# A trunk's RWKV output projection: first two weight slabs made ready earlier, in other buffers, and half row tiles put between the links of the last inversion

### What is the reference?

```python
def step(state, inp):
    r_t, w_t, k_t, v_t, kk_t, b_t = inp
    sa = jnp.einsum('bhij,bhj->bhi', state, -kk_t)
    state = (state * w_t[:, :, None, :] + sa[..., None] * b_t[:, :, None, :]
             + v_t[..., None] * k_t[:, :, None, :])
    y = jnp.einsum('bhij,bhj->bhi', state, r_t)
    return state, y
...
y = ((y - mean) * lax.rsqrt(var + GN_EPS)).reshape(B, S, D)
y = (y * gn_g.astype(jnp.float32) + gn_b.astype(jnp.float32)).astype(x.dtype)
bonus = (jnp.sum(rh * kh * r_k, axis=-1, keepdims=True) * vh).reshape(B, S, D)
return ((y + bonus) * g) @ w_o, v_first
```

### What was edited?

Slabs 0 and 1 of the projection are rounded (ScalarE) and their low parts taken (VectorE, before GpSimd) inside the last iteration; slabs 1 and 2 are loaded into the buffers of `k_a` and `r_k`, so that their loads do not wait for the last y but one. The first two left operands are begun there too. Row tiles of token tile 1 are put as halves around the corner of the inverse, turns of y are moved, and ScalarE's order is changed in the last iteration and in the last step.

```diff
-        out_hi = (spare_turned[:, 0, :], spare[:, 0, :], spare[:, 1, :], spare_kk[:])
-        out_lo = (spare[:, 2, :], spare[:, 3, :], spare_turned[:, 1, :], spare_k_k[:])
+        out_hi = (spare[:, 0, :], spare[:, 2, :], spare_kk[:], spare_turned[:, 0, :])
+        out_lo = (spare[:, 1, :], spare[:, 3, :], spare_k_k[:], spare_turned[:, 1, :])
+        out_raw = (raw[:, 0, :], k_a[:], r_k[:], raw[:, 3, :])
...
-        TURN_BANK = (2, 2, 3, 3, 4, 4, 6, 7)
+        TURN_BANK = (2, 1, 3, 4, 4, 4, 6, 7)
...
             def low_out(j):
+                pool.wait_ge(w_lo_ready, first_slab["rw_out"] + j)
                 pool.wait_ge(w_hi_ready, first_slab["rw_out"] + j + 1)
...
-            low_out(0)
-            low_out(1)
+            low_out(2)
             finish(Step(STEPS - 2))
-            low_out(2)
             low_out(3)
...
+            def last_iteration(q, s, before):
+                copy_diagonal(q)
+                copy_xa(s)
+                round_out(0)
+                turned_y(0, 0)
+                turned_y(1, 0)
+                copy_ua(s)
+                turned_y(2, 0)
+                left_begun(0)
+                copy_xb(s)
+                copy_left(q, 0)
+                copy_ub(s)
+                round_out(1)
+                left_begun(1)
+                copy_left(q, 1)
+                std_y(before)
+                scale_bonus(before)
+                copy_left(q, 2)
+                turned_y(0, 1)
+                copy_corner(q)
+                scale_y(before)
+                square_y(s)
+                round_out(2)
...
-            round_out(0)
-            round_out(1)
-            left_begun(0)
             copy_xa(last_step)
             std_y(Step(STEPS - 2))
             scale_bonus(Step(STEPS - 2))
+            turned_y(1, 1)
+            copy_ua(last_step)
             turned_y(2, 1)
-            copy_ua(last_step)
             scale_y(Step(STEPS - 2))
             copy_xb(last_step)
-            left_begun(1)
-            round_out(2)
             copy_ub(last_step)
...
+            def low_slab(j):
+                dve.wait_ge(w_hi_ready, first_slab["rw_out"] + j + 1)
+                dve.wait_ge(k_ready, STEPS)
+                dve.wait_ge(rk_ready, STEPS)
+                nc.vector.tensor_tensor(out_lo[j], out_raw[j], out_hi[j].bitcast(F32), ALU.subtract
+                                        ).then_inc(w_lo_ready, 1)
+
+            def last_iteration(q, s, before):
+                spread_rows(q)
+                sum_bonus(q)
+                invert_blocks(q)
+                variance_y(before)
+                low_slab(0)
+                low_begun(0)
+                grow(q, 0)
+                low_slab(1)
+                low_begun(1)
+                rstd_y(before)
+                grow(q, 1)
+                centre_y(s)
...
+            def rows_half(j, t, h):
+                rows_arrived(j, t)
+                tok, col = slice(t * P, (t + 1) * P), slice(h * HALF, (h + 1) * HALF)
+                for m, (a, w) in enumerate(((a_hi, out_hi[j]), (a_hi, out_lo[j]), (a_lo, out_hi[j]))):
+                    nc.tensor.matmul(bank[2 * t + h][:], a[:, j, tok], w[:, col], start=(j, m) == (0, 0), stop=False)
+
+            def last_iteration(q, s):
                 x_product(s)
-                if n:
-                    log_decays(n)
+                for t in range(TT - 1):
+                    turn_y(t, 0)
                 replicate(q)
                 u_top(s)
+                y_known(s)
+                x_carry(s)
+                level_left(q, 0)
+                u_bottom(s)
+                level_right(q, 0)
+                turn_y(0, 1)
+                level_left(q, 1)
+                y_rest(s)
+                level_right(q, 1)
+                rows_half(0, 1, 0)
+                rows_half(0, 1, 1)
+                corner_left(q)
+                rows_half(1, 1, 0)
+                corner_right(q)
+                rows_half(1, 1, 1)
...
             x_product(last_step)
-            turn_y(2, 1)
...
+            turn_y(1, 1)
             pe.wait_ge(placed, 4 * STEPS)
             pe.wait_ge(corner_ready, 2 * STEPS)
             u_top(last_step)
-            rows_out(0, 1)
+            rows_out(0, 0)
             x_carry(last_step)
             y_known(last_step)
+            turn_y(2, 1)
             u_bottom(last_step)
-            rows_out(0, 0)
+            rows_out(1, 0)
             y_rest(last_step)
-            rows_out(1, 1)
-            rows_out(1, 0)
-            turn_y(3, 0)
             rows_out(0, 2)
             rows_out(1, 2)
+            turn_y(3, 0)
             for t in (1, 0, 2):
                 rows_out(2, t)
+            rows_out(3, 1)
             turn_y(3, 1)
-            for t in (1, 0, 2):
+            for t in (0, 2):
                 rows_out(3, t)
```

More of the change, by code:

```diff
@@ L357, in _, with load @@
         def _(sp):
-            def load(name, source, i, j):
+            def load(name, source, i, j, dst=None):
                 n0 = first_slab[name]
@@ L363, in load @@
                     sp.wait_ge(w_lo_ready, i * SLOTS + (n0 + j - SLOTS + 1))
-                dst = raw[:, j, :]
+                dst = raw[:, j, :] if dst is None else dst
                 if KIND[name] == "columns":
@@ L411, in _ @@
                                         load_late(step - 2)
+                                sp.wait_ge(k_ready, STEPS)
+                            if (name, i, j) == ("rw_out", 0, 2):
+                                sp.wait_ge(rk_ready, STEPS)
+                            if (name, i, j) == ("rw_out", 0, 3):
                                 sp.wait_ge(y_summed, STEPS - 1)
-                            load(name, source, i, j)
+                            load(name, source, i, j, out_raw[j] if (name, i) == ("rw_out", 0) else None)
                         if (name, i) == ("v", 0):
@@ L650, in low_out @@
             def low_out(j):
+                pool.wait_ge(w_lo_ready, first_slab["rw_out"] + j)
                 pool.wait_ge(w_hi_ready, first_slab["rw_out"] + j + 1)
-                if j < 2:
-                    pool.wait_ge(tok_ready, 4 * STEPS)
-                elif j == 2:
+                if j == 2:
+                    pool.wait_ge(kk_scaled, STEPS)
+                else:
                     pool.wait_ge(y_summed, STEPS - 1)
-                else:
-                    pool.wait_ge(kk_scaled, STEPS)
-                nc.gpsimd.tensor_tensor(out_lo[j], raw[:, j, :], out_hi[j].bitcast(F32), ALU.subtract
+                nc.gpsimd.tensor_tensor(out_lo[j], out_raw[j], out_hi[j].bitcast(F32), ALU.subtract
                                         ).then_inc(w_lo_ready, 1)
-            low_out(0)
-            low_out(1)
+            low_out(2)
             finish(Step(STEPS - 2))
-            low_out(2)
             low_out(3)
@@ L1051, in iteration @@
             def iteration(q, s, n, before):
+                if not n:
+                    last_iteration(q, s, before)
+                    return
                 copy_diagonal(q)
                 copy_xa(s)
-                if n:
-                    square_kk(n)
+                square_kk(n)
                 if before:
@@ L1058, in iteration @@
                 copy_ua(s)
[L1059 to L1063, removed]
+                decays_of(n)
                 copy_xb(s)
@@ L1068, in iteration @@
                     std_y(before)
-                if n:
-                    norm_of(n)
+                norm_of(n)
                 copy_left(q, 1)
@@ L1076, in iteration, with round_out, left_buffer, left_begun @@
                 pass_state(s, range(PAIRS - 1, PAIRS))
[L1077 to L1081, removed]
+                turned_pairs(n)
                 copy_corner(q)
                 square_y(s)
+            def round_out(j):
+                act.wait_ge(raw_in[j], 16 * (first_slab["rw_out"] // SLOTS + 1))
+                act.wait_ge(tok_ready, 4 * STEPS)
+                act.wait_ge(rk_ready, STEPS)
+                if j == SLOTS - 1:
+                    act.wait_ge(y_summed, STEPS - 1)
+                nc.scalar.activation(out_hi[j], out_raw[j], ACT.Copy).then_inc(w_hi_ready, 1)
+            def left_buffer(k):
+                return a_hi[:, k, :] if k < SLOTS else late_hi[:, k - SLOTS, :]
+            def left_begun(k):
+                act.wait_ge(yT_ready[k // SLOTS], TT - 1)
+                if k < SLOTS:
+                    act.wait_ge(bonus_ready, STEPS)
+                    act.wait_ge(tok_ready, 4 * STEPS)
+                else:
+                    act.wait_ge(y_summed, STEPS)
+                nc.scalar.activation(left_buffer(k)[:, 0:DONE], yT[:, k, 0:DONE], ACT.Copy).then_inc(a_hi_begun, 1)
+            def last_iteration(q, s, before):
[21 more added lines that the diff above has]
+                round_out(2)
             decays_of(Step(1))
@@ L1094, in _ @@
             last_step = Step(STEPS - 1)
[L1096 to L1114, removed]
             def left_rest(k):
```

(106 more changed lines are left out.)

### Where does the old version spend its time?

One profiled execution on the slowest core, in us unless ns is written; L12 is line 12 of the kernel. 1 busy time (PEld: TensorE's weight loads), 2 busy tenths in 40 slices (PEclk: granted clock), 3 DMA queues, 4 the chain that ended last, 5 costly groups with the idle time before them and its releaser, 6 DMA issues.

```text
span 1337.7 us, 23124 instructions
## 1 busy us (share of the span) xinstructions
PE 1292.6 (97%) x9233; PEld 1064.6 (80%) x9233; DVE 686.0 (51%) x909; ACT 508.1 (38%) x878; POOL 579.4 (43%) x356
## 2 busy tenths in 40 slices
PE   7999999999999998999999999999999999999996
PEld 6888788888888885487777888888888888888885
DVE  2486831112244468845478788867651111344447
ACT  4363232223332223234354677766232233322230
POOL 4344344444444452135454456636064444444440
PEclk9999999999999998999999999997999999999998
DMA  7233253332554331274443122103343333323311
GB/s 272 76 95 125 61 143 95 94 94 78 152 143 114 94 95 48 100 268 155 152 150 105 35 60 71 34 19 111 95 136 100 95 98 105 95 95 94 96 61 63
DMA packets 113580, 139.54 MB, mean 104 GB/s; under 512 B 10416, under 2 KB 86240, under 8 KB 113504
## 3 DMA queue, kind: packets, MB, share of 16 engines
q1 hardware_dynamic: 108896, 121.67, 30.1%
q10 hardware_dynamic: 4608, 16.78, 3.4%
HBM read 123.76 MB, written 14.68 MB: 103 GB/s over the span
## 4 chain that ended last, share of the span: by engine, by line
PE 81%; DVE 14%; ACT 3%; issue 2%; DMA 0%; SPq 0%; ACTq 0%; DVEq 0%
PE bank L1703 37%; PE bank L1798 9%; PE bank L1800 9%; PE bank L1799 9%; PE bank L2010 2%; DVE a_lo L1174 2%; DVE x_tok L1204 2%; DVE x_tok L1206 2%; DVE stats L1193 2%; PE bank L1893 2%; DVE x_tok L1226 1%; PE bank L2058 1%; PE bank L2111 1%; PE bank L2174 1%; PE bank L2108 1%
## 5 line engine op out<-in xcount | busy, mean ns | idle before, releaser
L483 POOL TENSOR_TENSOR w_lo<-raw,w_hi 128x1024 fp32r<-128x1024 f32 x176 | 432.7, 2464 | 611.4 <-ACT w_hi L684 560.9
L684 ACT ACTIVATE w_hi<-raw 128x1024 fp32r<-128x1024 f32 x176 | 184.2, 1056 | 281.7 <-PE bank L1703 274.6
L1703 PE MATMUL bank<-w_hi,a_hi 128*128 128x512 f32 x756 | 235.6, 393 | 5.3 <-DVE a_lo L1174 5.3
L1798 PE MATMUL bank<-xT_hi,w_hi 128*128 128x512 f32 (+1 forms) x640 | 236.3, 369 | 3.9 <-POOL w_lo L483 3.9
L1799 PE MATMUL bank<-xT_lo,w_hi 128*128 128x512 f32 (+1 forms) x640 | 235.4, 368 | 0.0
L1800 PE MATMUL bank<-xT_hi,w_lo 128*128 128x512 f32 (+1 forms) x640 | 235.4, 368 | 0.0
L1703 PE MATMUL bank<-w_hi,a_lo 128*128 128x512 f32 x756 | 233.4, 390 | 0.0
L1703 PE MATMUL bank<-w_lo,a_hi 128*128 128x512 f32 x756 | 233.2, 390 | 0.0
L1174 DVE TENSOR_TENSOR a_lo<-big,a_hi 128x512 fp32r<-128x512 f32 x64 | 141.3, 2212 | 178.8 <-ACT a_hi L703 175.7
L1291 DVE TENSOR_TENSOR big<-relu 128x512 f32 (+1 forms) x64 | 45.8, 716 | 274.1 <-ACT relu L809 274.1
L1703 PEld LDWEIGHTS bank<-w_hi,a_hi 128*128 128x128 f32 x756 | 140.8, 188 | 39.7 <-issue 11.1
(11 more groups left out here) (304 smaller groups left out, 1651.8 us busy)
## 6 DMA issues: line engine op xcount, KB each, us to landing
raw<-in_ffn_w SPq DMA_DIRECT2D x128, 512.0 KB, 3.9
raw<-in_rw_w_rkv SPq DMA_DIRECT2D x24, 512.0 KB, 4.1
raw<-in_gm_w_in SPq DMA_DIRECT2D x16, 512.0 KB, 4.1
early<-proj SPq DMA_DIRECT2D x8, 1024.0 KB, 6.0
proj<-stage ACTq DMA_DIRECT2D x14, 512.0 KB, 3.5
proj<-low_stage ACTq DMA_DIRECT2D x10, 512.0 KB, 5.1
raw<-in_gm_w_out SPq DMA_DIRECT2D x8, 512.0 KB, 3.6
raw<-in_rw_w_o SPq DMA_DIRECT2D x8, 512.0 KB, 3.9
```

The lines of the kernel that those rows point to most:

```text
L483: nc.gpsimd.tensor_tensor(w_lo[:, j, :], raw[:, j, :], w_hi[:, j, :].bitcast(F32), ALU.subtract).then_inc(w_lo_ready, 1)
L684: nc.scalar.activation(w_hi[:, j, :], raw[:, j, :], ACT.Copy).then_inc(w_hi_ready, 1)
L1703: last = nc.tensor.matmul(bank[2 * t + h][:], a[:, j, tok], w[:, h * HALF:(h + 1) * HALF], start=start and m == 0, stop=stop and m == 2)
L1798: nc.tensor.matmul(dst, w_hi[:, j, col], xT_hi[:, k, tokens], start=k == 0, stop=False)
```

### What were the times without the change?

| what | value |
|---|---|
| median of three runs | 1344.61 us |
| the profiled execution | 1339.47 us, span 1337.7 us |
| TensorE busy over the span | 1292.6 us (97%) |
| last iteration's first x product starts | 885.65 us |
| wait for the spread rows | 0.91 us, until 889.45 us |
| last step's x product | 907.05 to 912.4 us |
| bottom of u, last step | 922.61 to 923.75 us |
| next row tile (six matmuls) | 923.68 to 925.3 us |
| last part of y, last step | 925.18 to 927.07 us |
| last turn of y | starts 937.01 us |

### What happened to the run time?

Slower: a run takes 0.57% more time than it did.

The changed kernel took 1348.28 us, the median of 20 runs, beside 1339.26 us for the kernel before in 20 runs: the ratio is 1.0057, with a 95% interval of 1.0047 to 1.0067. So it is slower, by about 7.6 us at that ratio; the two medians alone are 9.0 us apart, the upper end of the interval. One of the changed kernel's runs, 1406.8 us at a mean granted clock of 0.885, was slow and stands outside the ratio. (The three runs of before that the prediction started from lay high: 1344.61 us against 1339.26 us over 20.) The profiled execution's span went from 1337.7 to 1347.7 us.

A forecast was written before the change was run, and what follows sets the result against it. TensorE's in-order queue, in places waiting for ScalarE's copies, was taken to set the pace. A gain of about 1 us against 5 to 6 us for the lower clock was written as net about +3 us: 1347 us, range 1340 to 1354.

The forecast's parts named there:

- The gain: Around the inverse's corner: row tiles and y's turns fill waits, clock drop near 904 us goes, x's product ends near 909.5.
- The two waits: Last step: TensorE idle 3.7 us before x's carry, then another 3.2 us while ScalarE is late copying the bottom of x.
- The first term: Through the last part of y and two row tiles: a gain of about 1 us if the clock holds.
- The clock's term: Last step: the two gaps bring on the lower clock; work between them at half speed costs some 5 to 6 us more.
- The case for the other side: Last step: clock up through both gaps, bonus not late; 8 us gained, 1337 us; faster by over 0.5% given 0.13.

### Why was the prediction right in its mechanism and low in its size?

The prediction was 1347 us, most likely within half a per cent of before. The time, 1348.28 us, lay in the range, but the kernel became slower by 0.57% (0.47 to 0.67), just outside the half per cent: the outcome that had been given a chance of 0.27. Part of the agreement in the absolute time is luck: the median of before that it started from, 1344.61 us over three runs, was 5 us above the median of 20. The change that was forecast was about +3 us, and about +7.6 us was measured.

**The main cause.** The loss comes from ScalarE's program order in the last iteration and the last step, not from the slabs or the row tiles. Two copies that TensorE waits for stand behind work that nothing urgent needs: the copy of the top of u behind a bonus that waits for GpSimd's work on an earlier y (before the change the same bonus stood there, but GpSimd had finished 1.0 us ahead of it), and the copy of the bottom of x behind a turn's copy and 2.0 us of scaling. TensorE waited 3.16 and 3.20 us for them, and around these waits the clock was at its lower level (0.50, 1.2 GHz) for 24 us instead of 13.7. With both orders put right (that y scaled ahead of its bonus, the turn's copy put behind the copy of the bottom of x) and all else of the change kept, the clock stayed at 1.00 and the kernel took 1333.45 us: the whole loss gone, and 0.62% less than before the change.

**The gain was rightly seen.** The half row tiles (parts of the projection put around the corner of the inverse) and the moved turns were to keep TensorE busy where it had been busy 0.69 of 2 us and the clock had then been 0.50 for about 14 us. After, that window is full, at 1.00, and the last x product ends at 910.9 us instead of 912.4. The prediction said 909.5 from a start that turned out 0.72 us later; that is within what the same unchanged work before it varies between runs (883.9 to 886.4 us in the traces of the changed kernel and its four variants). What the half tiles alone are worth was not measured.

**The two waits were rightly seen.** The prediction worked out 3.7 us of idle time ahead of the carry of x and 3.2 us ahead of the bottom of u, from the moved scaling (2.0 us), four GpSimd operations of 1.27 us and ScalarE's copies. The trace has 3.16 and 3.20 us, and another 1.19 us ahead of the top of u, where the copy of x stood behind the moved scaling, a squaring and the rounding of a slab. The carry itself began at 919.51 us instead of the 917 that was worked out: 0.7 us from the later start, 0.7 us because the copy of the corner ended at 908.2 us where 906.8 had been worked out and the later start makes 907.5, 0.7 us because two of the four GpSimd operations took 1.60 us instead of 1.27 while VectorE worked on the gates, and the rest in small gaps. The Trainium skill (TensorE: Matmul & The Clock Gate, Architectural detail, on engine queue depths) says that ScalarE is strictly first in, first out while TensorE may only pull weight loads ahead; the trace agrees, in that a copy whose input was complete near 921.5 us was made at 930.17 us, behind a turn's copy that had not been released.

**The terms of the sum that were mis-sized.** The prediction set a gain of about 1 us, if the clock held, against 5 to 6 us for the lower clock and wrote about +3 us; its own terms make +4 to +5. The first term was too favourable. With matmuls whose results nothing reads put into the three waits and ScalarE's order left, the clock stayed at 1.00, and the kernel took 1342.12 us: level with before or a little slower (ratio 1.0009, 0.9995 to 1.0023), not 1 us faster. In its trace the last part of y ended 45.4 us after the first x product of the last iteration began, where 43.2 had been worked out; 1.9 of these 2.2 us are the carry's lateness. A wait of 1.71 us for the copy of the last turn of y came on top, which the prediction did not have.

The clock's term came out near its size, 6.2 us by the same run, but made up otherwise than forecast. Only the work between the two waits had been priced at half speed, at 5 to 6 us more. It took 8.1 us where the kernel with both orders put right takes 4.3, and the work behind the second wait, up to the end of the last part of y, also took 8.1 us instead of 4.5. There were two low stretches, and the first began at about 913.8 us, after the 1.19 us wait and ahead of the wait of 3.16 us that was to bring it on. The clock rose at about 927.4 us, as TensorE's work ran out, stood at 1.00 through a window in which TensorE did nothing, and fell at about 930.9 us as the work resumed. That the term's total agrees is in part luck. The Trainium skill (TensorE: Matmul & The Clock Gate, Part 1) calls the half rate the default that activity releases; the kernel with its waits filled agrees, at 1.00 where the unfilled one was at 0.50, but the idle window at 1.00 shows that the clock did not follow the activity at once.

**The two waits are nearly additive.** Scaling the earlier y ahead of its bonus alone gave 1338.11 us, 10.2 us less than the changed kernel; moving the turn's copy alone gave 1342.58 us, 5.7 us less; both 14.8 us. Each has its own low stretch behind it: with only the second wait left the clock was low for about 7 us, with only the first for about 14 us.

**The case for the other side.** A faster kernel, 1337 us, was to follow if the clock stayed up through both waits and the bonus was not late. With the waits filled, the clock did stay up, but the bonus was late, and the time only came level with before. With both conditions met by the two reorderings it was 1333.45 us, 7.3 us under the 1340.77 us of before in the same set of runs, where 8 us had been forecast. That case was real, but this change did not meet it.

### What carries over to other kernels?

When work is moved into idle places of one engine, go through the order of the engines that feed it: a copy on the critical chain should never stand behind an instruction whose own release comes from elsewhere, here a bonus behind GpSimd or a copy behind a later turn. Moving two instructions turned +0.57% into -0.62%. And count a wait of TensorE together with the clock behind it: of the 14.8 us between the changed kernel and the one with both copies in their place, some 6 us were work at half speed between and behind the waits.

### What did the runs show of the hardware that was not expected?

The lower clock can miss the wait and hit the work. With the turn's copy moved, so that only the wait ahead of the carry of x was left, TensorE stood still for 4.28 us up to 917.19 us at a granted clock of 1.00, and the clock fell to 0.50 at about 917.7 us, when it was busy again, and stayed there for some 14 us of full work. With the earlier y scaled ahead of its bonus again, so that only the wait ahead of the bottom of u was left, a 3.21 us wait ended at 920.05 us and the clock fell at about 921.8 us. A long wait is not needed either: in the changed kernel the clock fell at about 913.8 us, when TensorE's only wait since 904 us had been one of 1.19 us. With the turn's copy moved the same wait was there, 1.20 us until 910.20 us, and the clock stayed at 1.00 until 917.7 us. What decides between the two is not shown. Matmuls that compute nothing of use, 34 of them put into the waits, were worth 6.2 us.
